# Where the norm sums of a hybrid decoder layer are formed, and in which order the engines take the small work

## The edit

- The square sums of keys and queries: ScalarE squares a whole bank of 512 columns of the transposed tensor at once and VectorE sums it per head. Before, keys took eight ScalarE squares with a running sum, and queries eight one-column matmuls on a squared copy. Queries are now transposed for it as well.
- The decay product (slot 13) moves to slot 14, and the transposes of the keys (slot 13) to slot 15; the decay product is issued by heads. The convolution of tile 3 is taken up one tile later.
- On ScalarE the delta chain's copies of slots 57, 58, 60 and 62 stand ahead of the attention's work in the same slots; the squares of the output norm are whole, with sums on VectorE.
- The squares and sums of the very first norm go from ScalarE and VectorE to GpSimd; three loads and the constants' second part are issued by GpSimd.
- The beta and decay unit holds the high part of its 8 columns beside their low part in one weight tile, so two passes replace three, and the two halves are added afterwards.
- Nine matmuls without use for the result run ahead of the first product, and the spreading of the second norm's factor stands after tile 0 instead of in the middle of tile 1.

The diff, cut to its core:

```diff
...
         first_tail = ctx.enter_context(nc.semaphore("first_tail"))
+        warm_in = ctx.enter_context(nc.semaphore("warm_in"))
+        WARM = 9
         ready0 = ctx.enter_context(nc.semaphore("ready0"))
...
+        BA_COLS = 72
+
+        def ba_cols(t, r, lo, hi):
+            return slot(t, r, 0, KT).rearrange("p (k m) -> p k m", k=KT)[:, :, lo:hi]
+
         def split_head(L, u, r, use):
...
             nc.scalar.wait_ge(w_used.sem, w_used.at(L, u - 2))
+            if isinstance(u, int) and u % UNITS == U_BA:
+                nc.scalar.copy(ba_cols(whi, r, 0, BA_COLS), ba_cols(raw, r, 0, BA_COLS)).then_inc(w_head.sem, 1)
+                return
             n = used_tiles(u) if isinstance(u, int) else UT
...
+            if isinstance(u, int) and u % UNITS == U_BA:
+                nc.vector.wait_ge(w_head.sem, w_head.at(L, u + 1))
+                nc.vector.tensor_tensor(ba_cols(whi, r, 8, 16), ba_cols(raw, r, 0, 8), ba_cols(whi, r, 0, 8).bitcast(F32),
+                                        ALU.subtract).then_inc(w_tail.sem, 1)
+                return
             n = used_tiles(u) if isinstance(u, int) else UT
...
                 TE.wait_ge(xl_done.sem, xl_done.at(L, k + 1))
-                mm = product(banks[7][:, 0:N], U_BA % RING, k, tile_of(xh, k), tile_of(xl, k), k == 0, k == KT - 1)
+                both = slot(whi, U_BA % RING, k, k + 1)[:, 0:BA_COLS]
+                TE.matmul(banks[7][0:BA_COLS, 0:N], both, tile_of(xh, k), start=k == 0, stop=False)
+                mm = TE.matmul(banks[7][0:BA_COLS, 0:N], both, tile_of(xl, k), start=False, stop=k == KT - 1)
             mm.then_inc(w_used.sem, 1)
...
                            BA_[:, 0:2 * FULL].rearrange("p (b c) -> p b c", b=2)[:, :, 0:8]).then_inc(v_ba.sem, v_ba.mark("bt"))
-            VE.tensor_copy(bt[0:FULL, 16:24], BA_[0:FULL, 2 * FULL:2 * FULL + 8]).then_inc(v_ba.sem, v_ba.mark("bt2"))
+            VE.tensor_copy(bt[0:FULL, 16:24], BA_[0:FULL, 2 * FULL:2 * FULL + 8]).then_inc(v_ba.sem, v_ba.mark("bt sample"))
+            VE.wait_ge(v_ba.sem, v_ba.at(L, "bt sample"))
+            b3 = bt[:, 0:16].rearrange("p (b c) -> p b c", b=2)
+            VE.tensor_tensor(b3, b3, BA_[:, 0:2 * FULL].rearrange("p (b c) -> p b c", b=2)[:, :, 8:16],
+                             ALU.add).then_inc(v_ba.sem, v_ba.mark("bt both"))
+            VE.tensor_tensor(bt[0:FULL, 16:24], bt[0:FULL, 16:24], BA_[0:FULL, 2 * FULL + 8:2 * FULL + 16],
+                             ALU.add).then_inc(v_ba.sem, v_ba.mark("bt2"))
             VE.wait_ge(v_ba.sem, v_ba.at(L, "bt2"))
...
                           ACT.Square).then_inc(a_conv.sem, a_conv.mark("sq sample", grp))
-            if grp == "q":
-                SE.activation(sq4, cv[:, cv_off(grp):cv_off(grp) + 4 * N], ACT.Square).then_inc(a_conv.sem, a_conv.mark("sq", grp))
...
-        def pe_stats(L, n):
-
-            c, h = n // 4, n % 4
-            s3 = sq4.rearrange("p (h t) -> p h t", h=4)
-            if n == 0:
-                TE.wait_ge(a_conv.sem, a_conv.at(L, "sq", "q"))
-                TE.wait_ge(v_at.sem, v_at.at(L, "kT"))
-            TE.matmul(B7[:, 440 + n:441 + n], s3[:, h, tok(c)], one_col, start=True, stop=True)
-            if n == 7:
-                pe_stats_sample(L, "q")
-
         def pe_stats_sample(L, grp):
...
             TE.wait_ge(a_conv.sem, a_conv.at(L, "sq sample", grp))
+            if grp == "q":
+                TE.wait_ge(v_at.sem, v_at.at(L, "kT"))
             TE.matmul(B7[0:FULL, o:o + 1], osq[:, :], one_col, start=True,
...
-        def act_k_stats(L):
-            for c in range(2):
-                SE.wait_ge(pe_dn.sem, pe_dn.at(L, "k tok", c))
-                for h in range(H):
-                    SE.activation(hs(M[0][("T", "U")[c]], h), hs(CB[c][0], h), ACT.Square,
-                                  accum_out=kss[:, 4 * c + h:4 * c + h + 1]).then_inc(a_dn.sem, a_dn.mark("kss", c, h))
+        def squares(grp, c):
+            return M[{"k": 0, "q": 1}[grp]]["TU"][:, 512 * c:512 * c + 512]
+
+        def act_squares(L, grp, c):
+            SE.wait_ge(pe_dn.sem, pe_dn.at(L, grp + " tok", c))
+            bank = CB[c][0] if grp == "k" else CB[1][c]
+            SE.activation(squares(grp, c), bank[:, :], ACT.Square).then_inc(a_dn.sem, a_dn.mark("squares", grp, c))
+
+        def dve_squares(L, grp, c):
+            t = {"k": kss, "q": qss}[grp]
+            VE.wait_ge(a_dn.sem, a_dn.at(L, "squares", grp, c))
+            VE.tensor_reduce(t[:, 4 * c:4 * c + 4], hd4(squares(grp, c)), AX.X, ALU.add).then_inc(v_dn.sem, v_dn.mark("sum", grp, c))
+
+        def pe_q_turn(L, c):
+            if c:
+                TE.wait_ge(v_dn.sem, v_dn.at(L, "A", 1, 3))
+            else:
+                TE.wait_ge(a_dn.sem, a_dn.at(L, "K", 1))
+            pe_turn(L, c, lambda h: cvt("q", h)[:, tok(c)], CB[1][c], "q tok", (v_conv, ("silu", 1)))
...
             o = {"k": 0, "q": 40}[grp]
+            VE.wait_ge(v_dn.sem, v_dn.at(L, "sum", grp, 1))
+            VE.tensor_scalar(st[:, o:o + 8], {"k": kss, "q": qss}[grp][:, :], 1.0, 4 * EPS, ALU.mult,
+                             ALU.add).then_inc(v_dn.sem, v_dn.mark("ss", grp))
+
+        def dve_stats_sample(L, grp):
+            o = {"k": 0, "q": 40}[grp]
             VE.wait_ge(pe_dn.sem, pe_dn.at(L, "stats", grp))
-            if grp == "k":
-                VE.wait_ge(a_dn.sem, a_dn.at(L, "kss", 1, 3))
-            VE.tensor_scalar(st[:, o:o + 8], kss[:, :] if grp == "k" else B7[:, 440:448], 1.0, 4 * EPS, ALU.mult,
-                             ALU.add).then_inc(v_dn.sem, v_dn.mark("ss", grp))
             VE.tensor_scalar(st[0:32, o + 8:o + 9], B7[0:32, 408 + o:409 + o], 1.0, 4 * EPS, ALU.mult,
...
                 TE.wait_ge(v_dn.sem, v_dn.at(L, "tg", c, 3))
-            TE.matmul(CB[c][1][:, :], con[:, K_GT:K_GT + P], M[c]["B"][:, :], start=True,
-                      stop=True).then_inc(pe_dn.sem, pe_dn.mark("D", c))
+            for h in range(H):
+                mm = TE.matmul(hs(CB[c][1], h), con[:, K_GT:K_GT + P], hs(M[c]["B"], h), start=True, stop=True)
+            mm.then_inc(pe_dn.sem, pe_dn.mark("D", c))
...
             SE.wait_ge(v_dn.sem, v_dn.at(L, "o", c))
-            for h in range(H):
-                SE.activation(hs(M[0][("T", "Y")[c]], h), hs(M[c]["B"], h), ACT.Square,
-                              accum_out=oss[:, 4 * c + h:4 * c + h + 1]).then_inc(a_dn.sem, a_dn.mark("oss", c, h))
+            SE.activation(M[0]["T"] if c == 0 else hd4(M[0]["Y"][:, :]), hd4(M[c]["B"][:, :]),
+                          ACT.Square).then_inc(a_dn.sem, a_dn.mark("osq", c))
+
+        def dve_onorm_sum(L, c):
+            VE.wait_ge(a_dn.sem, a_dn.at(L, "osq", c))
+            VE.tensor_reduce(oss[:, 4 * c:4 * c + 4], M[0]["T"] if c == 0 else hd4(M[0]["Y"][:, :]), AX.X,
+                             ALU.add).then_inc(v_dn.sem, v_dn.mark("oss", c))
         def dve_onorm(L):
-            VE.wait_ge(a_dn.sem, a_dn.at(L, "oss", 1, 3))
+            VE.wait_ge(v_dn.sem, v_dn.at(L, "oss", 1))
             VE.wait_ge(v_dn.sem, v_dn.at(L, "rq2"))
...
                 pe_ba_turn(L)
-            if s == 13:
+            if s == 14:
                 pe_decay(L, 0)
+            if s == 15:
                 pe_k_turn(L, 0)
                 pe_k_turn(L, 1)
-            if s == 16:
                 pe_stats_sample(L, "k")
+            if s == 30:
+                pe_stats_sample(L, "q")
+            if s == 33:
+                pe_q_turn(L, 0)
+                pe_q_turn(L, 1)
             if s == 19:
...
                 dve_silu(L, 0)
-            if s == 14:
+            if s == 15:
                 dve_decay(L, 0)
-            if s == 17:
+            if s == 16:
+                dve_squares(L, "k", 0)
+                dve_squares(L, "k", 1)
                 dve_stats(L, "k")
+                dve_stats_sample(L, "k")
             if s == 19:
...
             if s == 33:
-                dve_q_factor(L)
                 dve_qk(L, 0)
+            if s == 36:
+                dve_squares(L, "q", 0)
+                dve_squares(L, "q", 1)
+                dve_stats(L, "q")
             if s == 40:
...
                 dve_o1(L)
+            if s == 61:
+                dve_onorm_sum(L, 0)
             if s == 63:
+                dve_onorm_sum(L, 1)
                 dve_onorm(L)
...
                 act_conv_sq(L, 0)
+            if s == 14:
                 act_decay(L, 0)
-                act_k_stats(L)
+            if s == 15:
+                act_squares(L, "k", 0)
+                act_squares(L, "k", 1)
             if s == 19:
...
                 act_q_sq(L, 0)
+            if s == 34:
+                act_squares(L, "q", 0)
+                act_squares(L, "q", 1)
             if s == 33:
...
                 act_conv_out(L)
+            if s == 57:
+                act_u0(L)
+            if s == 58:
+                act_S1(L)
+            if s == 60:
+                act_u1(L)
+                act_onorm(L, 0)
```

(82 more changed lines are left out.)

## The computation

```python
def rms_norm(x, w):
    xf = x.astype(jnp.float32)
    y = xf * lax.rsqrt(jnp.mean(xf * xf, axis=-1, keepdims=True) + EPS)
    return (y * w.astype(jnp.float32)).astype(x.dtype)

def l2_norm(x):
    return x * lax.rsqrt(jnp.sum(x * x, axis=-1, keepdims=True) + EPS)

def hybrid_layer(x, pos, lw, buf_k, buf_v, dn_state, conv_buf, is_prompt):
    B, T, _ = x.shape
    f32 = jnp.float32
    h = x + 0.5 * swiglu_ffn(rms_norm(x, lw['ffn1_norm']), lw['ffn1_w_gate_up'], lw['ffn1_w_down'])
    u = rms_norm(h, lw['mix_norm'])
    aq, ak, av, dn_raw, dn_z, dn_b, dn_a, gate_a, gate_d = split_in(u @ lw['w_in'])
    ...
    qkv, new_conv = short_conv(dn_raw, conv_buf, lw['conv_w'])
    dq, dk, dvv = jnp.split(qkv, [DN_QK, 2 * DN_QK], axis=-1)
    dq = l2_norm(dq.reshape(B, T, DN_HEADS, DN_DK).astype(f32)) * (DN_DK ** -0.5)
    dk = l2_norm(dk.reshape(B, T, DN_HEADS, DN_DK).astype(f32))
    dvv = dvv.reshape(B, T, DN_HEADS, DN_DV).astype(f32)
    beta = jax.nn.sigmoid(dn_b.astype(f32))
    g = -jnp.exp(lw['dn_A_log'].astype(f32)) * jax.nn.softplus(dn_a.astype(f32) + lw['dn_dt_bias'].astype(f32))
    if is_prompt:
        S0 = jnp.zeros((B, DN_HEADS, DN_DK, DN_DV), f32)
        o_d, S = gdn_chunked(dq, dk, dvv, g, beta, S0)
    else:
        o_d, S = gdn_recurrent(dq, dk, dvv, g, beta, dn_state.astype(f32))
    o_d = rms_norm(o_d, lw['dn_out_norm']) * jax.nn.silu(dn_z.reshape(B, T, DN_HEADS, DN_DV).astype(f32))
    o_d = o_d.reshape(B, T, DN_V).astype(x.dtype)

    br_a = o_a @ lw['w_attn_o']
    br_d = o_d @ lw['w_dn_o']
    h = h + (jax.nn.sigmoid(gate_a) * br_a + jax.nn.sigmoid(gate_d) * br_d) @ lw['w_out']
    y = h + 0.5 * swiglu_ffn(rms_norm(h, lw['ffn2_norm']), lw['ffn2_w_gate_up'], lw['ffn2_w_down'])
    return y, new_k, new_v, S.astype(x.dtype), new_conv
```

## The kernel as it stood

| what | value |
|---|---|
| time, median of 3 runs (range) | 1262.43 us (1262.34 to 1262.81) |
| the profiled execution: its own time / its span | 1265.03 us / 1263.2 us |
| busy share: TensorE, VectorE, ScalarE, GpSimd | 98%, 71%, 46%, 9% |
| mean granted TensorE clock | 0.995 of full |
| granted clock by 40 slices of the span | 9 tenths or more in each, but 8 in the ninth |
| first matmul starts at | 8.98 us, after a wait of 9.0 us |
| TensorE's other waits beside the rows below, both layers together | evacuation of a craw tile 1.1 us, of a gt tile 1.2 us; otok 1.2 us; wlo 1.5 us; st 0.9 us; smx 0.8 us; m0TU 0.4 us |
| share of the chain that ended last: TensorE, VectorE, ScalarE, DMA, GpSimd | 81%, 7%, 5%, 3%, 3% |

### Its profile

How to read it: one execution, slowest core, us unless ns; L and a number is a source line. 1 busy time by engine, 2 the same in 40 slices (tenths; PEclk the granted TensorE clock), 3 DMA queues, 4 the chain that set the end, 5 groups by cost and what they waited for, 6 DMA issues and landing times.

```text
span 1263.2 us, 25531 instructions
## 1 busy us (share of the span) xinstructions
PE 1234.0 (98%) x10118; PEld 1219.9 (97%) x10118; DVE 896.8 (71%) x1587; ACT 584.6 (46%) x839; POOL 109.7 (9%) x201
## 2 busy tenths in 40 slices
PE   6999999999999999999999999999999999999999
PEld 6999999889999999999999999999899999999999
DVE  6777655868659877775567776568775798777755
ACT  5444443633446444443444444445444465444443
POOL 1000001066000000000000001001740000000000
PEclk9999999989999999999999999999999999999999
DMA  7455756444334555545545556555333345545555
GB/s 273 169 199 172 259 200 236 175 145 148 134 109 146 196 187 184 188 171 202 194 166 200 173 193 209 199 196 176 123 132 134 109 171 197 197 170 191 175 200 167
DMA packets 38883, 226.20 MB, mean 179 GB/s; under 512 B 4761, under 2 KB 10209, under 8 KB 13569
## 3 DMA queue, kind: packets, MB, share of 16 engines
q1 hardware_dynamic: 29088, 205.19, 46.6%
q10 hardware_dynamic: 8896, 16.37, 3.7%
q0 software_dynamic: 832, 3.72, 0.9%
HBM read 216.69 MB, written 10.85 MB: 180 GB/s over the span
## 4 chain that ended last, share of the span: by engine, by line
PE 81%; DVE 7%; ACT 5%; DMA 3%; POOL 3%; issue 2%; ACTq 0%; DVEq 0%; SPq 0%
PE bank L332 25%; PE bank L333 24%; PE bank L334 24%; DVE wlo L313 2%; ACT whi L308 2%; POOL dinv L1126 1%; POOL dtmp L1122 1%; DVE cv L870 1%; DMA a_dram<-m1B 1%; PE bank L1047 1%; PE bank L1153 1%; DMA dblk<-a_dram 1%; DMA a_dram<-m0B 1%; DMA x<-xT 1%; PE bank L1733 0%
## 5 line engine op out<-in xcount | busy, mean ns | idle before, releaser
L332 PE MATMUL bank<-xh,whi 128*128 128x264 f32 x2032 | 592.7, 292 | 11.8 <-DVE xl L2584 9.0
L333 PE MATMUL bank<-xl,whi 128*128 128x264 f32 x2032 | 578.0, 284 | 0.0
L334 PE MATMUL bank<-xh,wlo 128*128 128x264 f32 x2032 | 577.6, 284 | 0.0
L313 DVE TENSOR_TENSOR wlo<-raw,whi 128x2048 fp32r<-128x2048 f32 (+2 forms) x248 | 437.2, 1768 | 34.3 <-ACT whi L308 33.0
L332 PEld LDWEIGHTS bank<-xh,whi 128*128 128x128 f32 x2032 | 385.1, 190 | 14.4 <-DVE wlo L2577 8.9
L333 PEld LDWEIGHTS bank<-xl,whi 128*128 128x128 f32 x2032 | 385.2, 190 | 0.4
L334 PEld LDWEIGHTS bank<-xh,wlo 128*128 128x128 f32 x2032 | 383.2, 189 | 0.0
L308 ACT CAST whi<-raw 128x2048 fp32r<-128x2048 f32 (+1 forms) x191 | 354.9, 1859 | 26.6 <-PE bank L334 21.5
L332 PE MATMUL bank<-hh,whi 128*128 128x264 f32 x704 | 200.4, 285 | 0.0
L334 PE MATMUL bank<-hh,wlo 128*128 128x264 f32 x704 | 199.8, 284 | 0.0
L333 PE MATMUL bank<-hl,whi 128*128 128x264 f32 x704 | 199.3, 283 | 0.0
(11 more groups left out here) (388 smaller groups left out, 1355.3 us busy)
## 6 DMA issues: line engine op xcount, KB each, us to landing
raw<-stream SPq DMA_DIRECT2D x193, 1024.0 KB, 4.8
states<-states ACTq DMA_DIRECT2D x4, 1024.0 KB, 5.0
out_dns<-states ACTq DMA_DIRECT2D x8, 512.0 KB, 3.0
raw<-stream SPq DMA_DIRECT2D x2, 512.0 KB, 6.6
t_dram<-pair POOLq DMA_DIRECT2D x2, 512.0 KB, 6.0
kc<-kct ACTq DMA_DIRECT2D x2, 512.0 KB, 6.2
vc<-vct ACTq DMA_DIRECT2D x2, 512.0 KB, 8.2
m0TU<-t_dram ACTq DMA_DIRECT2D x2, 512.0 KB, 3.7
```

Of the source, the lines that this page charges most:

```text
L313: return nc.vector.tensor_tensor(slot(wlo, r, lo, hi), slot(raw, r, lo, hi), slot(whi, r, lo, hi).bitcast(F32), ALU.subtract)
L332: nc.tensor.matmul(out, wh, mh, start=start, stop=False)
L333: nc.tensor.matmul(out, wh, ml, start=False, stop=False)
L334: return nc.tensor.matmul(out, wl, mh, start=False, stop=stop)
```

## A guess before measuring

TensorE, busy 98% of the span, was taken to bound the kernel; 3.2 + 3.0 + 2.4 + 2.0 + 1.5 - 0.2 = 11.9 us gained gave 1250 us, 8 times in 10 between 1245 and 1256.

## On the chip

Run time went up by 0.65%.

| what | before | after |
|---|---|---|
| median of 10 executions (range) | 1262.38 us (1259.13 to 1264.02) | 1269.79 us (1261.28 to 1277.72) |
| ratio after / before, 95% interval | | 1.0065 [1.0037, 1.0094] |
| span of the profiled execution, mean granted clock | 1263.2 us, 0.995 | 1259.4 us, 0.992 |

The changed kernel is slower, by 7.4 us in the median, and its executions spread over 16 us where those of before spread over 5 us. One of its ten executions took 2020.57 us at a mean granted clock of 0.552; it is left out of range and ratio, and the median of the nine others is 1269.63 us. The traced execution of the kernel before took 1265.03 us, 2.6 us more than its median.

A forecast was written before the change was run, and what follows sets the result against it.

The forecast's parts named there:

- the removed stalls: TensorE's waits expected to go: 3.2 us at query norms, 3.0 at key transposes, 2.4 at delta chain, 1.5 at first norm.
- VectorE's evacuations: Mix stage: six new VectorE sums per layer may delay evacuations and give back a microsecond or two.
- smaller stalls: Smaller stalls and the clock dip in the ninth slice may return as much as late evacuations, a microsecond or two.
- The 3.2 us of the norm matmuls': Query norms: the one-column matmuls go, and with them a 3.2 us stall on ScalarE's whole-group square.
- the 2.4 us of the delta chain's waits: Delta chain: its first copy goes ahead of the softmax exponentials on ScalarE, which should end 2.4 us of stalls.
- the beta and decay products: Beta and decay unit: 16 products instead of 24 per layer, 2.0 us gained in all.
- its swap for a wash: Query norm: 32 one-column records of 4.4 us leave, 32 transpose records of 4.6 us come; only the stall is gained.
- The key transposes' 3.0 us of stalls: Key transposes move behind a further half tile, so their 3.0 us of stalls on the silu should vanish.
- The first norm's sums on GpSimd: Start: 1.5 us wait for VectorE ends; 16 GpSimd operations take 6 to 17 us, perhaps done earlier than now.
- The strongest way to slower: First norm: GpSimd over 1.5 us per operation, sums about 8 us late; with late evacuations, near 1268 us; slower 0.04.

## Looking back

### Why the prediction was wrong

The forecast was 1250 us, 12 us faster; the kernel took 1269.8 us, 7.4 us slower, above the range that was given.

- **The main cause: the triangular solve on GpSimd now ends too late for TensorE.** The delta rule's systems are solved on GpSimd, stored to DRAM, and loaded again (as m0TU) for TensorE's products behind tile 19 of the combined projection. The stalls that the change removed lay ahead of tile 19 and had covered this round trip. Before, the solution lay in DRAM 9.3 us before tile 19 of the first layer began; after, 1.0 us, for it is stored 5.0 us later and TensorE arrives 3.3 us earlier. Its load, which ScalarE used to issue 8.1 us after the solution had landed, now has to wait for the landing: of the 8.1 us, 5.0 went to the later store and, by estimate, 4.4 to ScalarE coming to it earlier, so 1.3 us were missing. It then runs beside a 1 MB weight load and takes 8.1 instead of 3.7 us; TensorE stands 3.9 us and has the 1.2 GHz clock for 10.2 us. Together this cost 8.2 us in one traced execution and 15.5 us in another (10.9 and 4.6 in its two layers). Without it, as an estimate by subtraction, the two spans of 1259.4 and 1269.3 us would be 1251.2 and 1253.8 us, 12.0 and 9.4 us under the 1263.2 us of before (an execution 2.6 us over its median). Issuing the load of the solve's blocks one slot earlier, and changing nothing else, took the median from 1269.8 and 1271.1 us to 1260.0 us, 0.9979 [0.9948, 1.0010] of the kernel before; its trace has no such wait, though there the weight load also came 1.0 us later. When the products that need the solution were moved a tile back instead, the loss left tiles 19 to 21 and came two tiles later (1276.0 us): a step on ScalarE between them then stood behind GpSimd's convolution, which follows the second solve.
- **The step that failed** was to add the removed stalls up as a gain that stays. The prediction looked for what else could hold TensorE up among VectorE's evacuations and "smaller stalls", worth "a microsecond or two", and never at the chain that TensorE had not yet caught up with: TensorE's wait for the loaded solution was put at nothing, and it measured 3.9 us in one traced execution and 6.4 us in another. The trace of the kernel before already had a load of m0TU at 287.59 us and tile 19 at 288.7 us. The store of the solution, issued at 276.77 us, stood in the same trace, and the prediction made no use of it.
- **Where the load did not collide, the mix stage gained more than forecast.** In a layer without that wait it gained 7.4 us, against 5.2 us per layer forecast. The 3.2 us of the norm matmuls' and the 2.4 us of the delta chain's waits are gone; the delta chain brought 1.2 us per layer as forecast, the beta and decay products about 0.7 instead of 1.0. The surplus lies in the query norm. The prediction took its swap for a wash, with 32 transpose records of 4.6 us coming; 16 records of 2.0 us came for the 32 of 4.4 us that left. With the stall gone and, in that layer, 3.4 us at 1.2 GHz that the kernel before had there, the stretch gained 4.0 us.
- **The key transposes' 3.0 us of stalls "should vanish": the wait did, the time only partly.** About 2.0 us per layer came back in tile 7, where TensorE now waits for the evacuation of an output tile ahead of the convolution (4.6 us in both layers together, 1.1 before); in the second traced execution 3.4 us came back in the first layer, with the 1.2 GHz clock for 3.4 us.
- **The first norm's sums on GpSimd, booked as a gain of 1.5 us because they "may be done earlier than now", cost time.** The 16 operations took 1.0 to 1.1 us each in the mean, 17.1 us in all, at the upper end of the estimate of 6 to 17 us; they ended at 25.0 us, where VectorE had ended its sums at 23.5 us before. And they held up VectorE's splits of the first input into high and low parts (0.883 instead of 0.486 us each): TensorE ran 45 matmul records from 9 to 21 us instead of 88, with the 1.2 GHz clock for 10.2 us from 11.0 us on, and in the second traced execution 62, at full clock. The new start with its warm-up, alone on the kernel before, took 1266.2 us, 1.0029 [1.0011, 1.0046], 3.7 us more; undoing it in the changed kernel gave 1264.4 us, 5.4 us less. The share of the sums in this and that of the warm-up were not told apart.
- **The strongest way to slower had the time and not the cause.** It was GpSimd at over 1.5 us per first-norm operation, sums 8 us late, and 1268 us. The operations took 1.0 to 1.1 us, the sums came 1.5 us later, and TensorE's wait for them left the list; the loss at the start went through VectorE's splits, and the larger one came from the solve.
- **What stays open:** the old start and the earlier solve together gave 1256.8 us in the median, and 1250.24 us in the execution that ran at clock 1.000; the others up to 1267 us go with the granted clock (0.997 at 1255 to 1257 us, 0.988 at 1267.0 us), and what lowers it was not traced. Half-clock stretches with no wait ahead of them, such as one in tiles 26 and 27 that cost 3.1 us, were not explained. With half a tile of slack added to the earlier solve, the traced execution still had both loads of m0TU beside weight loads (7.7 and 6.8 us), so how far the earlier solve prevents that is not shown. The loads that the change gave to GpSimd to issue were never undone.

### What to carry to other kernels

Before a stall is booked as a gain, list the round trips that end behind it (a load through DRAM, a serial chain on a slow engine) and read how long each result was there before the next step took it up: that slack, 8.1 us here between the solution's landing and the issue of its load, is what the removed stalls may eat, and whatever makes the chain itself later, 5.0 us here, comes off it as well. When such a chain's length can't shrink, try to start it earlier in its engine's order, ahead of small work that waits on somebody else. Elementwise work moved to an idle GpSimd is not free while VectorE is on the path: price both engines' rows in the stretch where they meet.

### What the runs showed of the hardware

- A load of 128x512 float32 elements took 6.8 to 8.1 us when it was issued between 0.26 us ahead of a 1 MB weight load of another queue and 0.39 us behind it, and 3.7 to 5.2 us when it was issued 0.48 us or more ahead, in 22 transfers. Loads of the same size issued 2.0 to 2.8 us behind a weight load took 4.4 to 5.8 us, in 15 transfers.
- Elementwise operations of VectorE and GpSimd lengthen each other: VectorE's 264-element split went from 0.486 to 0.883 us beside GpSimd's sums, and GpSimd's solve from 15.4 to 18.1 us with VectorE busy 15.3 instead of 7.0 us beside it. In the timelines of the first layer, the solve's small operations took 0.26 us in the mean where VectorE ran nothing, and up to 1.49 us beside it.
- From within or behind TensorE's waits of 2.7 to 3.9 us for that load the granted clock was 1.2 GHz for 3.4 to 17 us, and TensorE lost 1.9 to 7.2 us more than the wait itself (4.58 less 2.7, 10.89 less 3.7).
- In one series the same kernel took 1261.3 to 1277.7 us, and the granted clock went with it in the main (0.992 at 1261.28, 0.983 at 1277.72 us).
